# The start of a two-layer diffusion backbone kernel: squares from token rows, first unit pairs in halves, modulation groups between them

## Chip, core and metric

One core of a Trainium2 chip runs the whole kernel in one launch. The metric is the device time of one execution in microseconds (us). The kernel before was timed three times: 2114.56 us median, 2114.05 us the lowest and 2117.85 us the highest.

## What is computed

Two layers act on 256 latent tokens `x` and 256 context tokens `h`, each 1024 wide. Only the first sub-layer matters here, a half-step SwiGLU feed-forward of all 512 tokens:

```python
mx = jnp.split((jax.nn.silu(c) @ mod_w[l] + mod_b[l])[:, None, :], N_MOD, axis=-1)
mh = jnp.split((jax.nn.silu(c_ctx) @ mod_w[l] + mod_b[l])[None, None, :], N_MOD, axis=-1)
x = x + 0.5 * mx[2] * swiglu(modulate(rms_norm(x, norm_ffn1[l]), mx[0], mx[1]), ffn1_w_in[l], ffn1_w_out[l])
h = h + 0.5 * mh[2] * swiglu(modulate(rms_norm(h, norm_ffn1[l]), mh[0], mh[1]), ffn1_w_in[l], ffn1_w_out[l])
```

`rms_norm` divides a token by the root of the mean of its squares, `modulate(u, shift, scale)` is `u * (1 + scale) + shift`, and `swiglu` splits `u @ w_in` into `a` and `g` and gives `(silu(g) * a) @ w_out`. The shift and scale of a sub-layer are columns of the product of `silu(c)` with the modulation matrix `mod_w`, so the first sub-layer can't start before parts of that product exist.

## The kernel before

All activations lie channel-major in SBUF: `x` has 8 blocks (`DC`) of 128 channels by 512 tokens. Each float32 product is made of three passes (`three`, lines 1213 to 1215): high part of the weights by high part of the input, high by low, low by high. So a unit, 1024 by 128 columns of a weight matrix applied to all tokens, is 8 channel blocks of 3 matmuls of 512 columns. Weights arrive in a ring of four slots (`RING`): SP issues the DMA into `w_raw` (`load`, line 335), ScalarE copies out the rounded high part `w_hi` (`hi`, line 456), and GpSimd subtracts it to get `w_lo` (`lo`, line 424). A feed-forward step is a pair of units, one for `a` and one for `g`; `pair` (line 1217 on) runs the first two pairs channel block by channel block, both units of a block together, each block behind its semaphore `u_ready`.

The start of the program is written by hand, one block of code for each engine, and each engine works its list in order:

- **SP** loads an identity, small vectors, both token arrays (`tok_rows`, line 329), two groups of 512 columns of `mod_w` (`mod_first`, line 339, 2 MB each), the first two weight units, two more groups, then weights as slots come free. A group is called by its place in the order 0, 1, 2, 3. Groups 0 and 1 hold what channel blocks 0 to 3 need of shift and scale, groups 2 and 3 what blocks 4 to 7 need.
- **TensorE** transposes the token rows into channel blocks (`turn_x`, 32 transposes, line 1353), VectorE copies each block from PSUM to `x` (line 1006), ScalarE squares the block (`square_at`, line 471), and VectorE adds the squares into `ssq` (`add_squares`, line 840). `mean_square(0)` (line 1263) then sums over the channels, ScalarE takes the root (line 486), VectorE takes the reciprocal and writes it on diagonals (`rstd_of`, lines 855 and 856), and `spread(0)` (line 1270) brings it to all partitions.
- A modulation group goes through `mod_rounds` (matmuls, line 1283), `copy_mod` on ScalarE (line 527), `mod_turn` (4 transposes, line 1291) and `mod_extract` on VectorE (line 901). After two groups, `columns_norm` (lines 819 to 821) makes the columns `colB` (shift) and `colA` (gain times 1 + scale), once for latent and once for context tokens, each operation waiting for the one before (`link`).
- `norm(0)` runs over the channel blocks: VectorE scales (line 871), ScalarE adds the shift and rounds (`u_hi`, line 510), VectorE subtracts (`u_lo`, line 884) and raises `u_ready`. Halfway, after block 3, it waits for the groups 2 and 3, which TensorE computes inside the first `pair` after the products of block 3 (line 1245 on).
- After `norm(0)` the feed-forward proceeds in a loop of pairs. From here on TensorE also works off further modulation groups, one for two pairs: group 4 has its rounds after the first pair and its turn after the second.

Inside `pair`, the first pair is split in the middle by these lines:

```python
if first and k == 0 and kk == DC // 2 - 1:
    for G in range(2, N_START):
        mod_rounds(G)
        mod_turn(G)
```

Of the kernel before, what the change touches and what calls it, by code (L numbers as in the profile page):

```python
# [26 lines left out]
ALU = mybir.AluOpType  # L27
# [3 lines left out]
P = 128  # L31
D = 1024
# [55 lines left out]
def build(nc, t, out):  # L88
# [113 lines left out]
    rstd_col = sb("rstd_col", [P, 2 * TT])  # L202
    rrec = sb("rrec", [P, 2, 2])
# [120 lines left out]
    def _(sp):  # L324
# [23 lines left out]
        for key in order:  # L348
            ph = phases[key]
            l = key[0]  # L350
            if len(key) == 4:
# [3 lines left out]
                if part == "in":  # L355
                    def body(i, steps=2):
                        for c in range(steps):
                            if ph.g0 == 0 and c == 0 and isinstance(i, int) and i == 0:
                                continue
# [90 lines left out]
    def _(act):  # L450
# [32 lines left out]
        def root_of(k):  # L483
            n = norm_tokens(k) // P
            act.wait_ge(S("ms_ready"), k + 1)
# [47 lines left out]
        def ffn(l, f):  # L533
# [7 lines left out]
            for half in (0, 1):  # L541
# [50 lines left out]
                def body(i, tail=False):  # L592
                    for c in range(2):
# [9 lines left out]
                        if half == 1:  # L603
                            square_at(m0 + c + i * 2, DC * nxt + c + i * 2, c, c + i * 2, norm_tokens(nxt))
                            if nxt < 6:
                                first_scaled(nxt, c, i)
                turns(act, DC // 2 - 1, body)
# [7 lines left out]
        for d in range(DC):  # L615
            square_at(d, d, d % 2, d, TOK)
        root_of(0)
        for G in range(2):
            copy_mod(G)
        first_hi(order[0])  # L620
        for j in range(2):
            hi(phases[order[0]], j, 1)
        norm(0)
        for l in range(DEPTH):
# [157 lines left out]
            for m in range(DC):  # L782
# [4 lines left out]
                square_at(out_step(l, 0) + m, DC * k + m, m % 2, m, norm_tokens(k))  # L787
# [15 lines left out]
    def _(dve):  # L803
# [8 lines left out]
        def columns_norm(k, d0=0, d1=DC):  # L812

            l, w = k // 3, k % 3
            gain = vec[:, l, V_N1 + DC * w + d0:V_N1 + DC * w + d1]
            for v in range(2):
                b0, b1 = 3 * DC * w + d0, 3 * DC * w + d1
                a0, a1 = b0 + DC, b1 + DC
                link(dve.tensor_tensor(colB[:, k, v, d0:d1], modcol[:, l, v, b0:b1], vec[:, l, b0:b1], ALU.add))
                link(dve.tensor_tensor(colA[:, k, v, d0:d1], modcol[:, l, v, a0:a1], vec[:, l, a0:a1], ALU.add))  # L820
                link(dve.scalar_tensor_tensor(out=colA[:, k, v, d0:d1], in0=colA[:, k, v, d0:d1], scalar=1.0, in1=gain,
                                              op0=ALU.add, op1=ALU.mult))
# [862 lines left out]
```

## Time and profile before

| what | value |
|---|---|
| time, median of 3 | 2114.56 us |
| lowest, highest | 2114.05, 2117.85 us |
| profiled execution, first to last instruction (span) | 2110.1 us |
| TensorE busy | 2022.3 us, 96% of the span |
| VectorE, ScalarE, GpSimd busy | 851.1, 673.3, 938.2 us |
| TensorE busy in the first two of 40 slices of the span | 3 and 8 tenths; 9 in nearly all others |

The profile was taken from one execution. Its page gives the span alone for that execution; the median of the timed runs is 4.5 us above this span, which is what lies around the first and the last instruction together with the difference between executions. In the page, TensorE's matmuls are pipelined, so their durations overlap, and the distance from start to start is what counts. A transpose or a float32 matmul of two float32 inputs shows as two records.

### The profile page before, as it was taken

Reading aid. Unit: us, or ns where it says so; the run is one execution under the profiler, and the core shown is the slowest. Engines: PE = TensorE matmul, PEld = TensorE weight load, DVE = VectorE, ACT = ScalarE, POOL = GpSimd, SP = SyncE. Lnnn points to the kernel's source line nnn. Section 1 sums busy time; section 2 is a strip of 40 time slices with the busy share of each in tenths; the row PEclk is TensorE's granted clock in tenths of the full one; section 3 lists DMA queues with packets and bytes.
Section 4 is the critical chain, followed back from the end, with each engine's and each line's share of the span. In section 5 each row is a group of like instructions: output and inputs, shape, how many; then the busy total and the mean of one; then the engine's idle time right before and its main releaser. Section 6 shows DMA issues by size and latency. Waiting matters only on the chain.

```text
span 2110.1 us, 30213 instructions
## 1 busy us (share of the span) xinstructions
PE 2022.3 (96%) x10694; PEld 1648.1 (78%) x10694; DVE 851.1 (40%) x1320; ACT 673.3 (32%) x1063; POOL 938.2 (44%) x424
## 2 busy tenths in 40 slices
PE   3899999999999999999999999999999799989998
PEld 2677777887667888878877887787788667989998
DVE  5323123347763123633123454322333665673313
ACT  3222222243453223422222242222214344444333
POOL 2244434343112444444534444444434332867886
PEclk8999999999999999999999999999999899999999
DMA  8454654244112332454354236434534421654564
GB/s 287 145 188 137 214 182 160 74 115 99 49 41 60 96 102 87 124 187 135 115 163 159 73 105 213 151 102 140 171 102 115 112 72 53 187 154 140 172 181 126
DMA packets 445425, 278.98 MB, mean 132 GB/s; under 512 B 33906, under 2 KB 407148, under 8 KB 445356
## 3 DMA queue, kind: packets, MB, share of 16 engines
q1 hardware_dynamic: 401868, 206.79, 33.4%
q10 hardware_dynamic: 43360, 71.05, 10.0%
q8 instruction: 42, 0.69, 0.1%
q0 software_dynamic: 128, 0.23, 0.0%
q14 instruction: 27, 0.22, 0.0%
HBM read 276.98 MB, written 1.05 MB: 132 GB/s over the span
## 4 chain that ended last, share of the span: by engine, by line
PE 81%; issue 7%; DVE 5%; POOL 4%; ACT 1%; ACTq 1%; DMA 1%; POOLq 0%; SPq 0%; DVEq 0%
PE bank L1213 25%; PE bank L1214 24%; PE bank L1215 24%; POOL w_lo L424 4%; PE bank L1283 3%; DVE rstd L1042 1%; PE bank L1469 1%; PE bank L1522 1%; ACTq L642 1%; PE bank L1540 1%; PE bank L1291 1%; DVE u_lo L884 1%; DMA tok_rows<-in_ctx 1%; DVE tmp L871 0%; PE bank L1254 0%
## 5 line engine op out<-in xcount | busy, mean ns | idle before, releaser
L424 POOL TENSOR_TENSOR w_lo<-w_raw,w_hi 128x1024 fp32r<-128x1024 f32 (+2 forms) x412 | 935.0, 2285 | 1159.2 <-ACT w_hi L456 1159.2
L1213 PE MATMUL bank<-u_hi,w_hi 128*128 128x512 f32 (+1 forms) x2016 | 742.5, 368 | 26.5 <-DVE u_lo L884 24.0
L1214 PE MATMUL bank<-u_lo,w_hi 128*128 128x512 f32 (+1 forms) x2016 | 728.1, 361 | 0.0
L1215 PE MATMUL bank<-u_hi,w_lo 128*128 128x512 f32 (+1 forms) x2016 | 727.5, 361 | 0.0
L1213 PEld LDWEIGHTS bank<-u_hi,w_hi 128*128 128x128 f32 x2016 | 386.7, 192 | 109.0 <-issue 41.5
L456 ACT ACTIVATE w_hi<-w_raw 128x1024 fp32r<-128x1024 f32 (+2 forms) x412 | 385.7, 968 | 173.6 <-PE bank L1215 167.8
L1215 PEld LDWEIGHTS bank<-u_hi,w_lo 128*128 128x128 f32 x2016 | 386.5, 192 | 57.9
L1214 PEld LDWEIGHTS bank<-u_lo,w_hi 128*128 128x128 f32 x2016 | 387.3, 192 | 55.5 <-issue 1.7
L929 DVE TENSOR_TENSOR hf<-bank,sg 128x512 f32<-128x512 f32 (+1 forms) x85 | 53.2, 626 | 583.0 <-ACT sg L551 583.0
L1213 PE MATMUL bank<-h_hi,w_hi 128*128 128x512 f32 (+1 forms) x704 | 256.6, 365 | 3.6 <-DVE x L913 3.1
L1214 PE MATMUL bank<-h_lo,w_hi 128*128 128x512 f32 (+1 forms) x704 | 255.3, 363 | 0.0
L1215 PE MATMUL bank<-h_hi,w_lo 128*128 128x512 f32 (+1 forms) x704 | 255.2, 363 | 0.0
L551 ACT ACTIVATE sg<-bank 128x512 f32<-128x512 f32 (+1 forms) x85 | 46.4, 545 | 654.1 <-PE bank L1215 654.1
L937 DVE TENSOR_TENSOR h_lo<-hf,h_hi 128x512 f32 (+3 forms) x88 | 179.5, 2040 | 9.4
L913 DVE SCALAR_TENSOR_TENSOR x<-bank,colG,x 128x256 f32 (+1 forms) x136 | 60.6, 480 | 274.6 <-PE bank L1215 271.2
L1213 PEld LDWEIGHTS bank<-h_hi,w_hi 128*128 128x128 f32 x704 | 132.8, 189 | 28.2 <-issue 6.1
L1215 PEld LDWEIGHTS bank<-h_hi,w_lo 128*128 128x128 f32 x704 | 132.8, 189 | 20.6
L1214 PEld LDWEIGHTS bank<-h_lo,w_hi 128*128 128x128 f32 x704 | 132.9, 189 | 20.5
L471 ACT ACTIVATE sq<-x 128x512 f32<-128x512 f32 (+3 forms) x56 | 31.9, 570 | 192.5 <-DVE x L913 183.0
L1164 DVE TENSOR_TENSOR tmp<-bank,sig 128x512 f32<-128x512 f32 (+1 forms) x42 | 20.8, 552 | 154.8 <-PE bank L1215 154.8
L757 ACT ACTIVATE sig<-bank 128x512 f32<-128x512 f32 (+1 forms) x42 | 20.6, 491 | 159.9 <-PE bank L1215 159.9
L1283 PE MATMUL bank<-mod_w,sil 128*32 128x512 f32 x512 | 61.6, 598 | 0.0
(152 smaller groups left out, 1587.2 us busy)
## 6 DMA issues: line engine op xcount, KB each, us to landing
w_raw<-in_ffn_w_in SPq DMA_DIRECT2D x176, 512.0 KB, 3.8
mod_w<-in_mod_w ACTq DMA_DIRECT2D x64, 1024.0 KB, 7.2
w_raw<-in_w_in SPq DMA_DIRECT2D x68, 512.0 KB, 3.6
w_raw<-in_ffn_w_out SPq DMA_DIRECT2D x64, 384.0 KB, 3.4
w_raw<-in_ffn_w_out SPq DMA_DIRECT2D x64, 320.0 KB, 3.4
mod_first<-in_mod_w SPq DMA_DIRECT2D x4, 2048.0 KB, 14.3
w_raw<-in_w_o SPq DMA_DIRECT2D x16, 512.0 KB, 4.0
w_raw<-in_w_in SPq DMA_DIRECT2D x16, 256.0 KB, 3.6
```

The costliest lines, as they stand in the source:

```text
L424: pool.tensor_tensor(w_lo[:, slot, 0:n, :], w_raw[:, slot, 0:n, :], w_hi[:, slot, 0:n, :].bitcast(F32), ALU.subtract).then_inc(S("w_lo_rea ...
L456: act.activation(w_hi[:, slot, 0:n, :], w_raw[:, slot, 0:n, :], ACT.Copy).then_inc(S("w_hi_ready"), 1)
L471: act.activation(sq[:, par, 0:n], x[:, bass.ds(m, 1), 0:n].rearrange("p a n -> p (a n)"), ACT.Square).then_inc(S("sq_ready"), 1)
L551: act.activation(sg[:, b, 0:n], bank[:, 2 * b + 1, 0:n], ACT.Silu).then_inc(S("silu_ready"), 1)
L642: act.dma_start(dst, src).then_inc(S("bias_loaded"), 16)
L913: last = dve.scalar_tensor_tensor(out=xs, in0=bank[:, b, cols], scalar=colG[:, k, v, bass.ds(m, 1)], in1=xs, op0=ALU.mult, op1=ALU.add)
L929: dve.tensor_tensor(hf[:, b, 0:n], bank[:, 2 * b, 0:n], sg[:, b, 0:n], ALU.mult).then_inc(S("h_prod"), 1)
L937: dve.tensor_tensor(h_lo[:, bass.ds(s, 1), 0:n].rearrange("p a n -> p (a n)"), hf[:, b, 0:n], hs.bitcast(F32), ALU.subtract).then_inc(S("h ...
L1213: pe.matmul(dst, w_hi[:, slot, kk, :], hi_[:, ka, 0:n], start=start, stop=False)
L1214: pe.matmul(dst, w_hi[:, slot, kk, :], lo_[:, ka, 0:n], start=False, stop=False)
L1215: return pe.matmul(dst, w_lo[:, slot, kk, :], hi_[:, ka, 0:n], start=False, stop=stop)
L1283: last = pe.matmul(bank[32 * j:32 * j + 32, 6, :], sil[:, MK * kh + j, :], w[:, j, :], start=kh == 0, stop=kh == 1)
```

## The change

It alters the order of work up to the end of the second pair of units, the source of the squares for the first norm, and how the columns of every norm are written.

- ScalarE squares the token rows themselves (128 tokens by 1024 channels, four times) and sums each row on the way (`accum_out`). The scratch output goes to `u_lo`. The root is taken from these sums, so `mean_square(0)` and the 8 additions into `ssq` go, and TensorE's transposes write banks 0 to 2 where they wrote 4 to 6.
- SP loads the first two weight units behind group 0, and the next two behind group 1. ScalarE splits the first two units before it copies groups 0 and 1, and the next two inside `norm(0)`, each ahead of the copy of group 2 or 3.
- TensorE does the rounds of group 0 before the last two `turn_x`, and `spread(0)` behind them.
- `start_pairs` takes the place of the first two calls of `pair`: blocks 0 to 3 of pair 0 (with the groups 2 and 3 between them), blocks 0 to 3 of pair 1, blocks 4 to 7 of pair 0, the rounds of group 4, blocks 4 to 7 of pair 1, the turn of group 4.
- `columns_norm` writes both token kinds in one operation: 3 where there were 6. As no square of the first norm counts in `ssq_added` any more, later counts drop by 8, and the first turn of one loop is written out (`peel`).

```diff
@@ sync
-        for G in range(2):
-            load_first(G)
-        for j in range(2):
-            load(phases[order[0]], [(0, P, 0, DC, t["ffn1_w_in"][0].rearrange("(k p) c -> p k c", p=P)[:, :, j * D_FF:j * D_FF + P])], j, 0, 0, 2)
+        def load_early(c):
+            for j in range(2):
+                col = j * D_FF + c * P
+                load(phases[order[0]], [(0, P, 0, DC, t["ffn1_w_in"][0].rearrange("(k p) c -> p k c", p=P)[:, :, col:col + P])], j, c, 0, 2)
+
+        load_first(0)
+        load_early(0)
+        load_first(1)
+        load_early(1)
         for G in range(2, N_START):
             load_first(G)
@@ scalar
             for d in range(DC):
                 if k == 0 and d == DC // 2:
                     for G in range(2, N_START):
+                        hi(phases[order[0]], G - 2, 1)
                         copy_mod(G)
...
-        for d in range(DC):
-            square_at(d, d, d % 2, d, TOK)
-        root_of(0)
+        for a in range(2 * TT):
+            act.wait_ge(rows_loaded[a // TT], 16)
+            act.activation(u_lo[:, 2 * a:2 * a + 2, :].rearrange("p a n -> p (a n)"), tok_rows[:, a, :], ACT.Square,
+                           accum_out=row_sq[:, a:a + 1]).then_inc(S("row_sq_done"), 1)
+        act.wait_ge(S("ones_set"), 3)
+        act.wait_ge(S("row_sq_done"), 2 * TT)
+        act.activation(root[:, 0:2 * TT], row_sq[:], ACT.Sqrt, bias=eps_col[:, 0:1], scale=1.0 / D).then_inc(S("root_ready"), 1)
+        first_hi(order[0])
         for G in range(2):
             copy_mod(G)
-        first_hi(order[0])
-        for j in range(2):
-            hi(phases[order[0]], j, 1)
         norm(0)
@@ vector
-            for v in range(2):
...
-                link(dve.tensor_tensor(colB[:, k, v, d0:d1], modcol[:, l, v, b0:b1], vec[:, l, b0:b1], ALU.add))
...
+            dve.tensor_tensor(colB[:, k, :, d0:d1], modcol[:, l, :, b0:b1], both(vec[:, l, b0:b1]), ALU.add)
+            link(dve.tensor_tensor(colA[:, k, :, d0:d1], modcol[:, l, :, a0:a1], both(vec[:, l, a0:a1]), ALU.add))
+            link(dve.scalar_tensor_tensor(out=colA[:, k, :, d0:d1], in0=colA[:, k, :, d0:d1], scalar=1.0, in1=both(gain),
+                                          op0=ALU.add, op1=ALU.mult))
...
-            if d:
-                add_squares(d - 1, (d - 1) % 2, TOK)
-        add_squares(DC - 1, (DC - 1) % 2, TOK)
@@ tensor
+        def start_pairs(n):
...
+            def half_pair(c, kk0, between=()):
...
+                for kk in range(kk0, kk0 + DC // 2):
+                    pe.wait_ge(S("u_ready"), kk + 1)
+                    for j, s in enumerate(slots):
+                        last = three(bank[:, 2 * c + j, 0:n], s, kk, u_hi, u_lo, kk, n, kk == 0, kk == DC - 1)
+                        if kk == DC - 1:
+                            last.then_inc(S("w_used"), 1)
+                    for step in between[kk - kk0:kk - kk0 + 1]:
+                        step()
...
+            half_pair(0, 0, (lambda: None, second_round, third_round, lambda: mod_turn(3)))
+            half_pair(1, 0)
+            half_pair(0, DC // 2)
+            mod_rounds(BG_BASE[0, 1])
+            half_pair(1, DC // 2)
+            mod_turn(BG_BASE[0, 1])
...
-        for d in range(DC):
+        for d in range(DC - 2):
             turn_x(d)
         pe.wait_ge(S("sil_ready"), 1)
-        mean_square(0)
-        for G in range(2):
-            mod_rounds(G)
-            mod_turn(G)
-            if G == 0:
-                spread(0)
+        mod_rounds(0)
+        for d in range(DC - 2, DC):
+            turn_x(d)
+        spread(0)
+        mod_turn(0)
+        mod_rounds(1)
+        mod_turn(1)
```

How the instructions then stand, at three places. First TensorE's list at the start, up to the first product, of the kernel before (`tok_rows` are the token rows, `mod_first` the modulation groups, `rstd` the diagonals):

```order
L1353 MATMUL bank<-ident,tok_rows 128x128 x32
L1263 MATMUL bank<-ones_mean,ssq 128x1 x4
L1283 MATMUL bank<-mod_first,sil 32x512 x8
L1291 MATMUL bank<-ident,mod_part 128x128 x4
L1270 MATMUL bank<-rstd,ones_f 128x512
```

And of the changed kernel:

```order
L1391 MATMUL bank<-ident,tok_rows 128x128 x24
L1318 MATMUL bank<-mod_first,sil 32x512 x8
L1391 MATMUL bank<-ident,tok_rows 128x128 x8
L1305 MATMUL bank<-rstd,ones_f 128x512
L1326 MATMUL bank<-ident,mod_part 128x128 x4
```

The sum over channels is gone, and a group's rounds stand ahead of the last two blocks of transposes.

Second, TensorE in the first pair. In the kernel before, from the last product of channel block 3 on (with the numbers of tiles left out, a product of any block reads alike; `mod_part` is a group's copied sums):

```order
L1215 MATMUL bank<-u_hi,w_lo 128x512
L1283 MATMUL bank<-mod_first,sil 32x512 x8
L1291 MATMUL bank<-ident,mod_part 128x128 x4
L1283 MATMUL bank<-mod_first,sil 32x512 x8
L1291 MATMUL bank<-ident,mod_part 128x128 x4
L1213 MATMUL bank<-u_hi,w_hi 128x512
```

In the changed kernel, from the last product of block 1 on:

```order
L1221 MATMUL bank<-u_hi,w_lo 128x512
L1318 MATMUL bank<-mod_first,sil 32x512 x8
L1219 MATMUL bank<-u_hi,w_hi 128x512
L1220 MATMUL bank<-u_lo,w_hi 128x512
L1221 MATMUL bank<-u_hi,w_lo 128x512
```

The rounds of group 2 moved ahead of the products of block 2; its turn comes behind those, and then the rounds of group 3.

Third, ScalarE from the root to the middle of the norm, before:

```order
L486 ACTIVATE root<-bank,eps_col 128x4
L527 ACTIVATE mod_part<-bank 128x512 x2
L456 ACTIVATE w_hi<-w_raw 128x1024 x4
L510 ACTIVATE u_hi<-tmp,colB 128x256 x8
L527 ACTIVATE mod_part<-bank 128x512 x2
```

and in the changed kernel:

```order
L628 ACTIVATE root<-row_sq,eps_col 128x4
L462 ACTIVATE w_hi<-w_raw 128x1024 x2
L534 ACTIVATE mod_part<-bank 128x512 x2
L517 ACTIVATE u_hi<-tmp,colB 128x256 x8
L462 ACTIVATE w_hi<-w_raw 128x1024
L534 ACTIVATE mod_part<-bank 128x512
L462 ACTIVATE w_hi<-w_raw 128x1024
L534 ACTIVATE mod_part<-bank 128x512
```

Two of the four splits moved ahead of the copies of groups 0 and 1, the other two into the middle of the norm.

## Rows read from the trace of the kernel before

**Rows 1.** The page, part 1 (busy us, share of span) and part 5 (last: mean ns | idle).

```profile
PE 2022.3 (96%) x10694; PEld 1648.1 (78%) x10694; DVE 851.1 (40%) x1320; ACT 673.3 (32%) x1063; POOL 938.2 (44%) x424
...
L456 ACT ACTIVATE w_hi<-w_raw 128x1024 fp32r<-128x1024 f32 (+2 forms) x412 | 385.7, 968 | 173.6 <-PE bank L1215 167.8
```

**Rows 2.** Windows view, six stretches: length, busy time per engine, clock, DMA.

```profile
24.20:29.70 5.50, 5.41 (x24) 2.37 (x24) 0.87 (x2) 0.73 (x2) 0.00 (x0) 0.50 1.03 385
35.10:47.79 12.69, 0.01 (x2) 0.03 (x1) 12.22 (x14) 5.00 (x8) 9.24 (x4) 0.58 0.79 234
47.79:54.82 7.03, 7.03 (x25) 5.46 (x25) 3.88 (x10) 1.81 (x4) 0.00 (x0) 0.79 0.05 14
54.82:65.57 10.75, 5.09 (x41) 1.67 (x40) 3.95 (x15) 2.90 (x6) 0.00 (x0) 0.95 0.42 140
65.57:73.86 8.29, 8.29 (x25) 6.39 (x25) 3.98 (x10) 2.33 (x5) 0.00 (x0) 0.66 0.19 72
75.71:86.77 11.06, 11.06 (x52) 9.07 (x49) 2.87 (x3) 2.03 (x3) 3.51 (x2) 1.00 0.87 285
```

**Rows 3.** Timeline, 12 to 30 us: start, us, engine, operation, [idle before].

```profile
14.02 1.48 DVE L1006 COPY x<-bank 128x512 f32<-128x512 f32 x2 [5.23 <-PE bank L1353]
...
22.01 0.69 DVE L1006 COPY x<-bank 128x512 f32<-128x512 f32 x1
...
26.00 3.64 PE L1283 MATMUL bank<-mod_first,sil 128*32 128x512 f32 x16
```

**Rows 4.** Timeline, 31 to 48 us, the chain up to the first product.

```profile
31.81 1.92 PE L1283 MATMUL bank<-mod_first,sil 128*32 128x512 f32 x16
...
35.14 0.19 DVE L901 TENSOR_REDUCE modcol<-bank 128x8 f32<-128x32 f32 x1 [3.04 <-PE bank L1291]
...
35.42 9.24 POOL L424 TENSOR_TENSOR w_lo<-w_raw,w_hi 128x1024 fp32r<-128x1024 f32 x4 [31.25 <-ACT w_hi L456]
35.56 2.22 DVE L820 TENSOR_TENSOR colA<-modcol,vec 128x4 f32<-128x4 f32 x1
...
44.91 1.66 DVE L871 SCALAR_TENSOR_TENSOR tmp<-x,colA,bank 128x256 f32<-128x256 f32 x4
...
47.79 0.77 PE L1213 MATMUL bank<-u_hi,w_hi 128*128 128x512 f32 x1 [12.68 <-DVE u_lo L884]
```

**Rows 5.** Timeline of SP's queue: start and us of an issue.

```profile
2.56 6.99 SPq L339 DMA_DIRECT2D mod_first<-in_mod_w  x2
...
14.64 5.00 SPq L335 DMA_DIRECT2D w_raw<-in_ffn_w_in  x1
```

**Rows 6.** DMA view at the first and the last of these issues: KB, last number us to landing.

```profile
mod_first<-in_mod_w SPq DMA_DIRECT2D x1, 2048.0 KB, 15.3
...
w_raw<-in_ffn_w_in SPq DMA_DIRECT2D x1, 512.0 KB, 11.3
```

**Rows 7.** Timeline, 54 to 66 us, between the halves of the first pair.

```profile
54.82 1.92 PE L1283 MATMUL bank<-mod_first,sil 128*32 128x512 f32 x16
...
60.69 0.66 PE L1291 MATMUL bank<-ident,mod_part 128*128 128x128 f32 x4 [0.72 <-ACT mod_part L527]
...
61.61 0.16 DVE L819 TENSOR_TENSOR colB<-modcol,vec 128x4 f32<-128x4 f32 x1
...
65.57 0.80 PE L1213 MATMUL bank<-u_hi,w_hi 128*128 128x512 f32 x1 [4.23 <-DVE u_lo L884]
```

**Rows 8.** Timeline, 74 to 87 us, the second pair.

```profile
74.48 4.74 POOL L424 TENSOR_TENSOR w_lo<-w_raw,w_hi 128x1024 fp32r<-128x1024 f32 x2 [29.82 <-ACT w_hi L456]
...
75.71 0.50 PE L1213 MATMUL bank<-u_hi,w_hi 128*128 128x512 f32 x1
...
86.77 0.60 PE L1291 MATMUL bank<-ident,mod_part 128*128 128x128 f32 x4
```

**Rows 9.** Groups of VectorE instructions by line: busy us, mean ns of one.

```profile
L937 DVE TENSOR_TENSOR h_lo<-hf,h_hi 128x512 f32 x54 | 140.1, 2594 | 6.7
...
L871 DVE SCALAR_TENSOR_TENSOR tmp<-x,colA,bank 128x256 f32<-128x256 f32 x88 | 37.9, 475 | 18.3 <-PE bank L1270 18.2
```

More of the change, by code:

```diff
@@ L357, in body @@
                         for c in range(steps):
-                            if ph.g0 == 0 and c == 0 and isinstance(i, int) and i == 0:
+                            if ph.g0 == 0 and isinstance(i, int) and i == 0:
                                 continue
@@ L603, in body @@
                         if half == 1:
-                            square_at(m0 + c + i * 2, DC * nxt + c + i * 2, c, c + i * 2, norm_tokens(nxt))
+                            square_at(m0 + c + i * 2, DC * (nxt - 1) + c + i * 2, c, c + i * 2, norm_tokens(nxt))
                             if nxt < 6:
                                 first_scaled(nxt, c, i)
-                turns(act, DC // 2 - 1, body)
+                turns(act, DC // 2 - 1, body, peel=half == 1 and nxt == 1)
                 body(DC // 2 - 1, tail=True)
@@ L814, in columns_norm @@
             l, w = k // 3, k % 3
+            b0, b1 = 3 * DC * w + d0, 3 * DC * w + d1
+            a0, a1 = b0 + DC, b1 + DC
+            both = lambda cols: cols.unsqueeze(1).to_broadcast([P, 2, d1 - d0])
             gain = vec[:, l, V_N1 + DC * w + d0:V_N1 + DC * w + d1]
[L816 to L822 removed]
+            dve.tensor_tensor(colB[:, k, :, d0:d1], modcol[:, l, :, b0:b1], both(vec[:, l, b0:b1]), ALU.add)
+            link(dve.tensor_tensor(colA[:, k, :, d0:d1], modcol[:, l, :, a0:a1], both(vec[:, l, a0:a1]), ALU.add))
+            link(dve.scalar_tensor_tensor(out=colA[:, k, :, d0:d1], in0=colA[:, k, :, d0:d1], scalar=1.0, in1=both(gain),
+                                          op0=ALU.add, op1=ALU.mult))
             if k:
@@ L992, in body @@
                         mod_extract(G, *mod_plan(l, f, G))
-                turns(dve, DC // 2 - 1, body)
+                turns(dve, DC // 2 - 1, body, peel=half == 1 and nxt == 1)
                 body(DC // 2 - 1)
@@ L1244, in pair @@
                         spread(k)
-                if first and k == 0 and kk == DC // 2 - 1:
-                    for G in range(2, N_START):
-                        mod_rounds(G)
-                        mod_turn(G)
             if early:
@@ L1257, in pair, with second_round, third_round @@
                         spread(k)
+        def start_pairs(n):
+            ph = phases[order[0]]
+            def half_pair(c, kk0, between=()):
+                slots = []
+                for j in range(2):
+                    slot, g, _ = ph.at(j, c)
+                    pe.wait_ge(S("w_lo_ready"), g + 1)
+                    slots.append(slot)
+                for kk in range(kk0, kk0 + DC // 2):
[6 more added lines that the diff above has]
+                        step()
+            def second_round():
+                mod_rounds(2)
+            def third_round():
+                mod_turn(2)
+                mod_rounds(3)
+            half_pair(0, 0, (lambda: None, second_round, third_round, lambda: mod_turn(3)))
[4 more added lines that the diff above has]
+            mod_turn(BG_BASE[0, 1])
         def mean_square(k):
-            pe.wait_ge(S("ssq_added"), DC * (k + 1))
+            pe.wait_ge(S("ssq_added"), DC * k)
             for a in range(norm_tokens(k) // P):
@@ L1311, in body @@
                 def body(i):
+                    if half == 0 and not k and isinstance(i, int):
+                        start_pairs(n)
+                        return
                     with_mods = mods and not (half == 0 and k and isinstance(i, int))
@@ L1352, in turn_x @@
             for a in range(2 * TT):
-                last = pe.transpose(bank[:, 4 + d % 3, P * a:P * a + P], tok_rows[:, a, P * d:P * d + P], ident[:])
+                last = pe.transpose(bank[:, d % 3, P * a:P * a + P], tok_rows[:, a, P * d:P * d + P], ident[:])
             last.then_inc(S("x_turned"), 1)
```

15 lines of the change are left out of this document (7 added, 8 removed).

## Prediction

> **What bounds the kernel now.** I read the page first: TensorE is busy for 96% of the span [rows 1], so outside its idle stretches nothing can be won but matmul time, and the change removes next to none. The windows view says where the idle stretches lie. At the start TensorE does nothing from 35.1 to 47.8 us while VectorE is busy for 12.22 of these 12.69 us; it works for 5.09 of the 10.75 us between 54.82 and 65.57; its granted clock is 0.50 to 0.79 of full speed in the stretches behind an idle one and 1.00 from 75.71 on [rows 2]. The timeline then gives the chain to the first product at 47.79 [rows 4]: rounds of group 1 from 31.81 to 33.73, copy and turn and extract until 35.33, six tiny column operations until 44.91, scale, round and subtract until 47.79. From 75.71 on TensorE runs without a gap, and the turn of group 4 starts at 86.77 [rows 8]; the work behind it is the same in both kernels. So the question is how early the changed kernel reaches this turn, and the difference should stay to the end.
>
> **Why the columns cost 9.6 us.** The column operations read two SBUF tensors of 4 columns each. At 61.61, with GpSimd idle, one took 0.16 us [rows 7]. At 35.56, beside four splits of GpSimd that ran without a pause for 9.24 us, one took 2.22 us [rows 4], about one split (9.24 / 4 = 2.31). h_lo, with two SBUF inputs too, averages 2594 ns, but the scale operation, with one input in PSUM, 475 ns with GpSimd 44% busy [rows 1, 9]. So an operation with two SBUF inputs waits for the end of the split that runs.
> The Trainium skill ("GPSIMD Engine Reference", Specifications) says that GpSimd's SBUF interfaces are shared with VectorE, with contention when VectorE reads two SBUF inputs or uses a 2-port mode. It speaks against splitting weights earlier, and I weigh this as a rival below; without any such contention the columns would already have cost about 6 x 0.2 = 1.2 us, 8.4 us of my gain would not be there, and the time would be 2101.8. The trace agrees with this page of the Trainium skill: 2.22 us beside the splits, 0.16 without them.
>
> **The change, up to the first product.**
> - Squares: four ScalarE passes over 1024 columns; a split of that size averages 968 ns [rows 1], so about 4 us behind the rows, which are there before the first copy of x at 14.02 [rows 3]. The root is there at about 17 to 19, even at double the price. It hides behind the copies of x. The 8 additions and the sum over channels go; the last copy of x came at 22.01 [rows 3].
> - Group 0 is issued at 2.56 and lands 15.3 us later, at 17.9 [rows 5, 6]. TensorE has six blocks transposed by then. Rounds at full clock take 1.92 [rows 4], until 19.8; then two blocks, and their copies at 0.69 each end at about 21.7.
> - Diagonals (two SBUF inputs, about 0.7): units 0 and 1 are 1 MB behind group 0 and, at the 385 GB/s of rows 2, land at about 19.3 and 20.6. The first split of GpSimd runs from 20.3 to 22.6 and the diagonals wait for it, until 23.3. Spread and turn of group 0 end at about 25.
> - Group 1: up to it the queue holds exactly the bytes that it held before up to the second unit, which was issued at 14.64 and landed 11.3 later, at 25.9 [rows 5, 6]. By rate: 3.15 MB behind 17.9 at 385 GB/s gives 26.1. So the rounds of group 1, which started at 31.81, start at **25.9**. This is later than the 25 of the point above, by 1 us: the transfer is what is late next.
> - The rounds: 1.92 at full clock [rows 4], 3.64 at half clock [rows 3]. TensorE is idle for much of 21 to 25.9, and in the stretch behind the like pause before 24.2 the clock was 0.50 [rows 2]: I take 3.64, so 29.5.
> - Copy, turn, extract: 35.33 - 33.73 = 1.6. Columns: three operations at 0.2 with GpSimd idle (its two splits end at about 25.6, the next wait for the middle of the norm) = 0.6. Scale to first product: 47.79 - 44.91 = 2.9 [rows 4].
> - Sum: 25.9 + 3.6 + 1.6 + 0.6 + 2.9 = **34.6** against 47.79: 13.2 us gained.
>
> **From the first product to the turn of group 4.** Before, 86.77 - 47.79 = 39.0 us. Now, if TensorE is never starved:
> - 96 matmuls in four halves: 48 took 11.06 at full clock [rows 2], so 22.1.
> - Rounds of groups 2, 3 and 4: 3 x 1.92 = 5.8 [rows 4, 7]. Turns of 2 and 3: 0.66 at most [rows 7], less when pipelined; 0.5 each = 1.0.
> - Low clock at the start: before, the two halves of pair 0 took 7.03 and 8.29 [rows 2] against 11.06 / 2 = 5.53, so 1.5 and 2.8 lost, each after a pause. Now there is one such start: 2.1.
> - Sum **31.0**: 8.0 us gained, of which the second pause gives most.
> What hides the rest: the second half of the norm needs 65.57 - 60.69 = 4.9 from the turn of group 3 to its first product [rows 7]; the first half of pair 1 covers 5.5, a margin of only 0.6 and the 0.6 that three column operations save. If it is gone, the loss is what sticks out. Groups 2 and 3 should land at about 34.3 and 39.8 (2 MB at 385 GB/s each, 1 MB of units ahead) and are wanted at about 39 and 43. The splits of pair 1 now run inside the norm, behind u_hi of block 3: they begin about when u_lo of block 3 ends. The splits for the third pair took 5.4 from the end of pair 0 (73.86 to 79.22 [rows 2, 8]); TensorE reaches that pair 1.9 + 5.5 + 0.5 = 7.9 after it, so 2.5 us are left of a margin of 7.9.
> The later norms' columns and the written-out first turns of a loop I cost at nothing: from -0.2 to +0.2 each, one operation of 0.16 [rows 7] either way, beside matmuls.
> Turn of group 4 at 34.6 + 31.0 = 65.6, against 86.77: **21.2 us gained**. The profiled span of 2110.1 would become 2088.9; the median of the runs shown is 4.5 above the span, and 2114.6 - 21.2 = **2093.4 us**. About 0.2% (4.2 us) is what a measurement of this kernel can tell from no change.
> A second rule bears on the start. The low clock behind each pause is in rows 2. The Trainium skill ("TensorE: Matmul & The Clock Gate", What's actually happening) holds that the throttled state is the default and activity releases it, which speaks against leaving 4 us of idle time ahead of the first product. By this rule of the Trainium skill the halves start slow, as the 2.1 above has it, and the sum stays at 2093.4; with a full clock throughout them it would be 2091.3.
>
> **Rivals.**
> 1. *Forecast*, 2091 to 2096: bounds of the terms are the landing (25.0 to 27.5), the low-clock loss (1.5 to 2.8), the turns (0.4 to 0.7 each), and the position of TensorE's slow stretch. Chance 0.63.
> 2. *The clock is kind*: full speed at the rounds of group 1 (-1.7) and at the products (-2.1), so 2089.6. For it: TensorE now has rounds and transposes at 18 to 21 and turns just ahead of 25.9. Against: every pause of the old start was followed by 0.50. Chance 0.10.
> 3. *The splits hold VectorE after all*: the diagonals lose to both splits and not to one (2.3, less 1.0 of slack: +1.3), and the splits of pair 1 come late enough to meet the last u_lo and the second columns (2 x 2.3, less about 1.0 of cover: +3.6): together +4.9, so 2098.3. For it: four column operations in a row paid it [rows 4]. Against: GpSimd has two pairs of splits with a pause between, not four in a row. Chance 0.14.
> 4. *Transfers come later*: units between the groups cost the queue a pause and group 1 lands at 29 in place of 25.9, and group 3 after 43: +3 to +5, so 2096.5 to 2098.5. For it: an issue of a unit held SP for 5.00 us [rows 5]. Against: the same bytes in another order. Chance 0.10.
> 5. *Slower*: the low clock stays. 24 matmuls at half clock take 2 x 5.53, so all four halves at it add 22.1 - 2.1 = 20 and the rounds 3 x 1.72 = 5.2: 2118.6, slower by 0.19%, and 11.1 more for each pair of the loop that it also covers: 2129.7 with one. It decides from the point where the low level outlasts the third half. Rows 2 speak against it: both starts reached the full level before 24 matmuls were through. Chance 0.01.
> 6. *No change*: what is gained is lost in the third pair, because its splits are late by the whole gain; the margin of 2.5 us computed above would have to be wrong by over 20. Chance 0.02, with other mishaps that I can't price.
>
> **Numbers.** Predicted 2093.4. The range takes rivals 2, 3 and 4 in to their sums: 2089.0 to 2098.5, with cases 5 and 6 and what lies beyond the bounds left out. Faster by over 0.2%: 0.97; within 0.2%: 0.02; slower: 0.01.
>
> **What would show it.** First product at about 34.6; rounds of group 1 released by their transfer at about 25.9; no column operation over 0.3 us; the diagonals at 0.7 to 1.5 us; TensorE without a pause from the first product on; the turn of group 4 at about 65.6, and from there the same distance to the end as before. The prediction is wrong if the first product comes later than 38, if the halves wait for u_lo or w_lo, or if the third pair waits for its splits.

## The result, and the profile after

The changed kernel took 2105.86 us (median; 2102.66 to 2112.95), the kernel before on the same chip 2114.57 us (2110.66 to 2118.52). The ratio is 0.9958, 95% interval 0.9949 to 0.9967: 8.9 us faster, 0.42%, with 7.0 to 10.8 us inside the interval. (A ratio is taken over the means of all runs, so a gain read from it can differ a little from that of the medians, here 8.7.) The forecast was 21.2 us. So 12.3 us are missing, and the time lies above the range.

The profiled execution after took 2107.84 us, of which 2105.9 are span. The page's line of busy times and the timeline of the start:

```profile
PE 2032.5 (97%) x10686; PEld 1644.9 (78%) x10686; DVE 844.5 (40%) x1291; ACT 672.0 (32%) x1063; POOL 937.8 (45%) x424
```

```profile
18.07 1.92 PE L1318 MATMUL bank<-mod_first,sil 128*32 128x512 f32 x16 [0.51 <-DMA mod_first<-in_mod_w]
...
20.49 5.10 POOL L430 TENSOR_TENSOR w_lo<-w_raw,w_hi 128x1024 fp32r<-128x1024 f32 x2 [16.31 <-ACT w_hi L462]
...
22.03 1.35 DVE L865 TENSOR_TENSOR rstd<-ident,rstd_col 128x512 f32<-128x512 f32 x1
...
25.06 1.06 PE L1326 MATMUL bank<-ident,mod_part 128*128 128x128 f32 x4
...
26.37 2.28 PE L1318 MATMUL bank<-mod_first,sil 128*32 128x512 f32 x16 [0.25 <-DMA mod_first<-in_mod_w]
...
30.28 0.17 DVE L828 TENSOR_TENSOR colB<-modcol,vec 128x8 f32<-128x8 f32 x1
30.37 0.16 DVE L829 TENSOR_TENSOR colA<-modcol,vec 128x8 f32<-128x8 f32 x1
30.56 0.17 DVE L830 SCALAR_TENSOR_TENSOR colA<-colA,vec 128x8 f32<-128x8 f32 x1
...
33.64 0.47 PE L1219 MATMUL bank<-u_hi,w_hi 128*128 128x512 f32 x1 [3.62 <-DVE u_lo L893]
```

The last columns are as in [rows 3]; the name in brackets is what ended the idle time ahead. Read against [rows 4], the three column operations at 30.28, 30.37 and 30.56 take 0.17, 0.16 and 0.17 us where one took 2.22. The diagonals (`rstd`, at 22.03) take 1.35, for 0.69 without a split beside them; GpSimd's two splits run from 20.49 on, and the diagonals begin while the first is under way. The rounds of group 1 start at 26.37 and wait for their transfer. The first product is at 33.64, against 47.79.

The windows view from 18 us on (columns as in [rows 2]):

```profile
25.00:33.64 8.64, 4.06 (x26) 1.61 (x24) 3.48 (x12) 2.30 (x5) 0.59 (x1) 0.88 1.08 378
33.64:45.73 12.09, 12.09 (x65) 7.19 (x65) 4.07 (x11) 4.91 (x8) 4.74 (x2) 0.86 0.91 293
45.73:64.27 18.54, 18.54 (x91) 13.89 (x90) 10.04 (x23) 7.91 (x13) 4.74 (x2) 1.00 0.63 219
```

From the first product on TensorE has no gap: 12.09 busy of 12.09 us, 18.54 of 18.54. The turn of group 4, behind the second pair, is at 64.27:

```profile
57.42 4.74 POOL L430 TENSOR_TENSOR w_lo<-w_raw,w_hi 128x1024 fp32r<-128x1024 f32 x2 [13.29 <-ACT w_hi L462]
...
64.27 0.60 PE L1326 MATMUL bank<-ident,mod_part 128*128 128x128 f32 x4
```

In [rows 8] it was at 86.77. So **22.5 us are gained by then, and the forecast was 21.2**. But the spans of the two profiled executions differ by 2110.1 - 2105.9 = 4.2 us only, so what is missing was lost behind this point. (The medians differ by more than these two executions: the one of after lies 2.0 us above its median, and its time is 1.9 above its span; with the same 1.9 the one of before lies 2.6 below its median.) To find where, I compared the starts of the same instruction in both traces. The gain is 22.5 us up to about 180 us. In the feed-forward loop that follows it falls from 22.3 to 21.1 within 75 us, and then again and again in other stages, in small pieces: 15.0 at 857 us, 12.7 at 1248, 9.6 at 1454, 7.9 at 1637 (times of before). In the loop nothing waits. The windows view of this piece, first before, then after, from the same instruction to the same instruction:

```profile
205.00:280.00 75.00, 75.00 (x369) 56.39 (x366) 8.63 (x21) 17.54 (x22) 28.61 (x16) 1.00 0.63 205
```

```profile
182.70:258.90 76.20, 76.20 (x369) 56.48 (x366) 8.76 (x21) 17.54 (x22) 28.78 (x16) 1.00 0.63 202
```

Both hold the same 369 matmuls, TensorE is busy all the time, its clock is 1.00 in both, and one takes 1.2 us longer. A slower step with no wait and no lower clock must be in the matmuls themselves. The timeline of TensorE in the middle of a feed-forward output phase shows it. Before:

```profile
999.89 0.39 PE L1213 MATMUL bank<-h_hi,w_hi 128*128 128x512 f32 x1
1000.11 0.39 PE L1214 MATMUL bank<-h_lo,w_hi 128*128 128x512 f32 x1
1000.34 0.39 PE L1215 MATMUL bank<-h_hi,w_lo 128*128 128x512 f32 x1
...
1001.25 0.39 PE L1213 MATMUL bank<-h_hi,w_hi 128*128 128x512 f32 x1
```

After:

```profile
983.85 0.39 PE L1219 MATMUL bank<-h_hi,w_hi 128*128 128x512 f32 x1
984.08 0.40 PE L1220 MATMUL bank<-h_lo,w_hi 128*128 128x512 f32 x1
984.32 0.39 PE L1221 MATMUL bank<-h_hi,w_lo 128*128 128x512 f32 x1
...
985.25 0.39 PE L1219 MATMUL bank<-h_hi,w_hi 128*128 128x512 f32 x1
```

Six products of 512 columns (last start minus first) take 1.36 us before and 1.40 after: 226.7 ns and 233.3 ns from one to the next. The code of these products isn't touched. Groups by line and form say the same for all of them, and name which: the mean of `h` rises, that of `u` doesn't. Before, then after (busy us, mean ns):

```profile
L1214 PE MATMUL bank<-u_lo,w_hi 128*128 128x512 f32 x1408 | 553.4, 393 | 0.0
...
L1214 PE MATMUL bank<-h_lo,w_hi 128*128 128x512 f32 x528 | 205.5, 389 | 0.0
```

```profile
L1220 PE MATMUL bank<-u_lo,w_hi 128*128 128x512 f32 x1408 | 552.0, 392 | 0.0
...
L1220 PE MATMUL bank<-h_lo,w_hi 128*128 128x512 f32 x528 | 208.5, 395 | 0.0
```

The means are of overlapping durations, so the distance from start to start is the better measure: it rises for products with `h` (3 passes of 528), with `cat` and with `mg` (3 of 64 each), 1968 in all, and 1968 x 6.6 ns = 13.0 us. Products of 256 columns with the same operands (3 x 304 = 912) became a little faster, 120 to between 116 and 119 ns. Matched one by one between the two traces, the 1968 are 12.7 us slower and the 912 are 1.8 us faster: together 10.9 of the 12.3 us that are missing.

What changed for these operands is where they lie. A line of the change that the diff above doesn't show allots a new small tensor for the row sums, in front of `pad`:

```diff
+    row_sq = sb("row_sq", [P, 2 * TT])
```

It takes 32 bytes of each partition (its four numbers are 16 bytes, and each tensor begins at a multiple of 32). `h`, `cat` and `mg` are placed behind it and moved up by 32 bytes; `u_hi`, `u_lo`, `w_hi` and `w_lo` lie in front of it and stayed. Before the change `u_hi` began at byte 34816 of a partition, `w_hi` at 83968, `w_lo` at 100352, `h_hi` at 145408 and `h_lo` at 167936, all multiples of 1024. After it `h_hi` begins at 145440.

### The profile page after: what moved, and what is told of

Read it like the earlier page. It is cut to its first block, busy times and chain, and to the rows that moved or that the text cites. A ratio compares the mean times of both kernels' runs of the same rounds, so it can differ in the third digit from the quotient of the medians.

```text
span 2105.9 us, 30110 instructions
## 1 busy us (share of the span) xinstructions
PE 2032.5 (97%) x10686; PEld 1644.9 (78%) x10686; DVE 844.5 (40%) x1291; ACT 672.0 (32%) x1063; POOL 937.8 (45%) x424
## 4 chain that ended last, share of the span: by engine, by line
PE 82%; issue 7%; DVE 4%; POOL 4%; ACTq 1%; ACT 1%; SPq 1%; DMA 1%; POOLq 0%; DVEq 0%
PE bank L1219 25%; PE bank L1221 24%; PE bank L1220 24%; POOL w_lo L430 4%; PE bank L1318 3%; PE bank L1508 1%; DVE rstd L1048 1%; ACTq L651 1%; PE bank L1561 1%; PE bank L1579 1%; PE bank L1326 1%; DVE u_lo L893 1%; DMA mod_first<-in_mod_w 1%; SPq L336 1%; DVE tmp L880 0%
## 5 line engine op out<-in xcount | busy, mean ns | idle before, releaser
L477 ACT ACTIVATE sq<-x 128x512 f32<-128x512 f32 (+3 forms) x48 | 26.9, 560 | 188.3 <-DVE x L922 188.3
```

Source lines behind the costliest of these rows:

```text
L477: act.activation(sq[:, par, 0:n], x[:, bass.ds(m, 1), 0:n].rearrange("p a n -> p (a n)"), ACT.Square).then_inc(S("sq_ready"), 1)
```

## Experiments

**The theory**: the place of the operands costs what is missing. **Rivals**: the low-clock stretches at the later norms (the two traces have them at different places), or the columns and the written-out loop turns of the change. `pad` is an unused tensor behind the new one, so its length moves `h`, `cat` and `mg`, with the working tensors placed beside them, and changes no instruction.

**e1**, the changed kernel with the shift taken out:

```diff
-    sb("pad", [P, 144])
+    sb("pad", [P, 136])
```

> The changed kernel with the tensor pad 32 bytes shorter (136 columns for 144), which puts h_hi and all that is placed behind it back at the SBUF addresses of the kernel before. Address theory: products with h_hi, h_lo, cat and mg return from 233 to 234 ns start to start to 227 ns; 1968 products of 512 columns x 6.6 ns = 13.0 us come back, so the time is 21 to 23 us below the kernel before, near 2092.5. Rival (the later phases are slower because the code lies elsewhere or is in another order): the pitch stays at 233 and the time at 2106.

Measured: 2095.4 us (2089.76 to 2097.54), ratio to before 0.9901 (0.9885 to 0.9918), so 20.9 us faster than before (19.3 by the medians). The first product is at 32.43 and the turn of group 4 at 64.06, against 33.64 and 64.27 in the changed kernel. Products are at 226.7 ns again:

```profile
999.80 0.39 PE L1220 MATMUL bank<-h_lo,w_hi 128*128 128x512 f32 x1
...
1001.16 0.39 PE L1220 MATMUL bank<-h_lo,w_hi 128*128 128x512 f32 x1
```

**e2**, the kernel before with the same 32 bytes and nothing else of the change:

```diff
-    sb("pad", [P, 144])
+    sb("pad", [P, 152])
```

> The kernel before with pad 32 bytes longer, nothing else. Address theory: the out phases go from 227 to 233.3 ns, 1968 x 6.6 ns = 13.0 us, so about 2127.5. Rival (code or order): within 1 us of the kernel before, pitch 227.

Measured: 2130.32 us, ratio 1.0073 (1.0058 to 1.0088), 15.4 us slower; six products take 1.40 us:

```profile
999.82 0.40 PE L1214 MATMUL bank<-h_lo,w_hi 128*128 128x512 f32 x1
...
1001.22 0.40 PE L1214 MATMUL bank<-h_lo,w_hi 128*128 128x512 f32 x1
```

e1 and e2 settle the main cause: the shift alone slows either kernel, and without it the change brings nearly what was forecast. The place within the program agrees: in e1 the gain on the kernel before is 22.7 us at 500 us and still 24.1 at 1637, where the changed kernel has 7.9 left. The size is less well settled. The products account for 10.9 us, e1 stands 10.5 below the changed kernel by medians, and e2 lost 12.3 to 18.6. At least 1 us of e2's loss I can't name.

A second, smaller loss stays in e1: of the 24.1 us, 17.3 are left at the end of its profiled execution. The largest single piece is one stretch of the second layer's attention, with the same 270 matmuls in both. Before, then e1:

```profile
1637.00:1700.00 63.00, 51.00 (x270) 42.23 (x270) 45.66 (x75) 24.76 (x42) 23.98 (x10) 0.89 0.45 116
```

```profile
1612.87:1679.39 66.52, 51.71 (x270) 42.67 (x270) 47.08 (x75) 24.62 (x42) 23.93 (x10) 0.87 0.43 109
```

It is 3.5 us longer in e1 than before, and 4.4 in the changed kernel. It goes with the changed kernel and not with the shift: this stretch takes 63.0 to 63.8 us in the four traces of the kernel before and its variants, and 65.3 to 68.0 in all ten of the changed kernel and its variants. TensorE waits there. Which part of the change causes it is open; the written-out loop turns and the columns were in all ten.

**e3**, the changed kernel with pad 152, so that `h`, `cat` and `mg` lie 64 bytes up.

> The changed kernel with pad 32 bytes longer, so that h_hi starts 64 bytes behind its place in the kernel before. If it is the start within 64 bytes that counts, this is as fast as the version with pad shorter (about 2092.5, pitch 227). If the exact old address or a coarser unit (128 bytes and up) counts, it stays at 233 ns and 2106. Code or order as the cause: 2106 too.

Measured: 2096.74 us, ratio 0.9913 (0.9898 to 0.9928), not apart from e1. The three passes of `h` are at 229.0, 231.1 and 226.5 ns (high by high, low by high, high by low, each counted from the start of the product before it): a mean of 228.9, about a third of the loss.

```profile
999.83 0.39 PE L1220 MATMUL bank<-h_lo,w_hi 128*128 128x512 f32 x1
...
1001.20 0.39 PE L1220 MATMUL bank<-h_lo,w_hi 128*128 128x512 f32 x1
```

**e4**, the kernel before, with `h_lo` 32 bytes up behind a gap (and `sg`, `hf` and `mod_w`, which lie behind it), and `h_hi` where it was:

```diff
         h_hi = place(st, "h_hi", [P, FH, TOK], F32R)
+        place(st, "gap_lo", [P, 8])
         h_lo = place(st, "h_lo", [P, FH, TOK], F32R)
```

> The kernel before with 32 bytes between h_hi and h_lo, so that h_lo (with sg, hf and mod_w) moves alone. Address theory: only the product with h_lo slows, one of three, to 233 or 234 ns, and the two with h_hi stay at 227: 528 x 6.6 ns = 3.5 us, about 2118. If a pair of tensors must lie alike, all three change. Rival (code or order): no change.

Measured: 2123.46 us, ratio 1.0038 (1.0023 to 1.0053). All three passes are slower, at 230.2, 231.7 and 233.1 ns, though two of them read only `h_hi`, which didn't move; from the start of a high by low to that of the next high by high, with no moved operand in either, it is 230.2. `cat` and `mg` stay at 227. I had thought that each product pays for its own operand, and that is wrong: neighbours in the queue pay too. One reading is that the start of a product overlaps the weight load or the end of the one next to it; no run here shows that.

**e5**, e1 with `h` 128 bytes up, `cat` 96 and `mg` 192 (gaps of 32, 24 and 24 elements ahead of them):

```diff
+        place(st, "gap_h", [P, 32])
...
+        place(st, "gap_cat", [P, 24])
...
+            place(st2, "gap_mg", [P, 24])
```

> The changed kernel with pad 136 and gaps so that h_hi and h_lo start 128 bytes, cat 96 bytes and mg 192 bytes behind their places in the kernel before. Seen so far (ns start to start at 512 columns, mean of the three passes): 226.7 at the old place, 233.3 at 32 bytes, 228.9 at 64. If a place within 128 bytes counts, h at 128 is at 227, cat at 96 at about 233 like 32, mg at 192 at 229 like 64. If every offset from the old place slows it, h too is above 228. If a start at a multiple of 64 is enough on its own, all but cat are at 227.

Measured: 2102.63 us in one run. `h` is at 233.0 ns, `cat` at 232 to 236, `mg` at 233.2, `u` at 227. So 96, 128 and 192 bytes cost as much as 32.

**e6**, the changed kernel with the weights moved up as well, and the pad cut so that the rest stays:

```diff
+    sb("gap_w", [P, 8])
     w_hi = sb("w_hi", [P, RING, 8, P], F32R)
...
-    sb("pad", [P, 144])
+    sb("pad", [P, 128])
```

> The changed kernel with w_hi and w_lo 32 bytes behind their places and all of u, h, cat and mg at the old ones. If it is the start of the moving tensor by itself that counts, all products stay at 227 ns. If it is where the weights lie against the moving tensor, all products slow to 230 or more, those with u too, and the kernel by up to (3936 + 1968) x 6.6 ns = 39 us.

Measured: 2122.3 us in one run. Now `u`, which had always been at 227 ns, is at 233:

```profile
300.05 0.40 PE L1220 MATMUL bank<-u_hi,w_hi 128*128 128x512 f32 x1
...
301.45 0.40 PE L1220 MATMUL bank<-u_hi,w_hi 128*128 128x512 f32 x1
```

Since `h` has moved with the pad cut too, it lies back at its place of before and only the weights are 32 bytes up; all of its products are at 233. The time is 26.9 us above e1's median, less than the 39 at most that was expected (the expectation counts 3936 products of `u`; the traces hold 4224, and these slow by 5.4 ns and not 6.6).

**e10**, the changed kernel with `u`, weights, `h`, `cat` and `mg` all 32 bytes up (a gap of 8 ahead of `u_hi`, pad 136):

> The changed kernel with u, w_raw, w_hi, w_lo, h, cat and mg all 32 bytes behind their places in the kernel before. If only the place of the weights against the moving tensor counts, all products are back at 227 ns and the time is near 2095. If each tensor's own start counts, all products are at 230 ns or more and the time near 2122 or above.

Measured: 2102.09 us in one run, and every product of 512 columns is at 227 ns:

```profile
999.99 0.39 PE L1222 MATMUL bank<-h_hi,w_lo 128*128 128x512 f32 x1
...
1001.35 0.39 PE L1222 MATMUL bank<-h_hi,w_lo 128*128 128x512 f32 x1
```

With e6 and e10 it is clear that no tensor has a bad place by itself: what counts is the place of the weights against that of the other operand. The time of e10 isn't that of e1 although its products are. In the windows view of 25.1 to 42.2 us, e1 first:

```profile
25.10:42.20 17.10, 12.35 (x62) 6.90 (x66) 7.36 (x21) 6.61 (x12) 3.03 (x2) 0.80 1.06 372
```

```profile
25.10:42.20 17.10, 11.46 (x41) 5.82 (x43) 7.37 (x21) 5.07 (x10) 2.78 (x2) 0.50 1.09 353
```

The granted clock was 0.50 throughout in e10, 0.80 in e1, and TensorE came through 41 matmuls where e1 did 62. That covers 4.0 us at the turn of group 4 (68.08 against 64.06); 3.5 more come behind it. It is a single execution, so whether its places cause that is open. But e3's profiled execution shows the same at the start, a clock of 0.50 from 25 to 33 us and a first product at 35.21, and it was the slowest of e3's five (2102.71 us, median 2096.74), so one run can't tell a place's effect from it.

**e11**, e1 with `h` 512, `cat` 256 and `mg` 1024 bytes up (gaps of 128, 64 and 192 elements):

> The version with pad 136, with h 512 bytes, cat 256 bytes and mg 1024 bytes behind their places. Seen: 233 ns at 32, 96, 128 and 192 bytes, 229 at 64. In the kernel before all operand tensors start at multiples of 1024 bytes. If 1024 is the unit, mg is at 227 and the other two at 229 to 233. If 256 is the unit, all three are at 227. If 512, cat alone is slow.

Measured: 2090.18 us in one run, all products at 227 ns. So 32, 96, 128 and 192 bytes cost 6.6 ns a product, 64 bytes a third of it, and 256, 512 and 1024 nothing.

The other four runs take the parts of the change one by one. They rest on e1, as in the changed kernel itself the shift hides a part of everything.

**e12**, e1 with the splits of units 0 and 1 behind the copies of the groups, as before the change:

```diff
-        first_hi(order[0])
         for G in range(2):
             copy_mod(G)
+        first_hi(order[0])
```

> The version with pad 136, with ScalarE's first two splits behind the copies of groups 0 and 1, as in the kernel before. GpSimd's splits then run from about 29.5 to 34 and the first product waits for both and for u_lo, which meets them: 2.5 to 3.5 us later than at 32.4, so 2098 to 2099. Rival (early splits only cost VectorE its diagonals, 0.7 us): no change, or 0.7 us sooner.

Measured: 2097.07 us, ratio 0.9922 (0.9905 to 0.9938). By time the interval overlaps e1's, so the runs alone don't decide it. In the trace the turn of group 4 comes 4.2 us later than in e1. The timeline shows why:

```profile
29.92 4.64 POOL L430 TENSOR_TENSOR w_lo<-w_raw,w_hi 128x1024 fp32r<-128x1024 f32 x2 [25.73 <-ACT w_hi L462]
29.95 2.34 DVE L829 TENSOR_TENSOR colA<-modcol,vec 128x8 f32<-128x8 f32 x1
32.33 2.26 DVE L830 SCALAR_TENSOR_TENSOR colA<-colA,vec 128x8 f32<-128x8 f32 x1
...
37.49 0.77 PE L1219 MATMUL bank<-u_hi,w_hi 128*128 128x512 f32 x1 [7.89 <-DVE u_lo L893]
```

`colA` is written twice, and each time it ends a moment after a split does: 2.34 and 2.26 us, for 0.16 and 0.17 in the changed kernel.

**e8**, the reverse: the kernel before with only its splits moved ahead of the copies of groups 0 and 1. The rival was that the column chain costs its length whatever GpSimd does.

```diff
+        first_hi(order[0])
         for G in range(2):
             copy_mod(G)
-        first_hi(order[0])
```

> The kernel before with one thing moved: ScalarE splits the first two units ahead of the copies of groups 0 and 1 and the other two behind them, as before. If VectorE's column operations took 2.2 us because GpSimd's splits ran beside them, they take 0.2 us here, since units 2 and 3 land at 37.7 and 39.2; the first product comes 5 to 8 us sooner (some u_lo may meet the later splits), 2107 to 2110. Rival (the chain of links costs it, whoever runs): the column operations keep 2.2 us and the time stays at 2114.6.

Measured: 2108.32 us against 2114.31, ratio 0.9973 (0.9962 to 0.9984). In the timeline:

```profile
37.92 0.17 DVE L820 TENSOR_TENSOR colA<-modcol,vec 128x4 f32<-128x4 f32 x1
...
39.36 4.93 POOL L424 TENSOR_TENSOR w_lo<-w_raw,w_hi 128x1024 fp32r<-128x1024 f32 x2 [6.84 <-ACT w_hi L456]
...
41.61 2.97 DVE L884 SCALAR_TENSOR_TENSOR u_lo<-tmp,colB,u_hi 128x256 fp32r<-128x256 f32 x2 [1.05 <-ACT u_hi L510]
...
44.72 0.76 PE L1213 MATMUL bank<-u_hi,w_hi 128*128 128x512 f32 x1 [7.26 <-DVE u_lo L884]
```

All six column operations took 0.16 or 0.17 (one is shown), though they are chained as before, and in the trace of before four of them took 2.22 to 2.27, as this one:

```profile
37.81 2.27 DVE L821 SCALAR_TENSOR_TENSOR colA<-colA,vec 128x4 f32<-128x4 f32 x1
```

So the rival falls. But only 3.1 us of the some 9 came through, as the two later splits now ran beside `u_lo`, of which two took 2.97 us (0.88 in e12). The wait had moved; in the changed kernel the later splits begin at 37.82, after the `u_lo` of the first half, and it doesn't come back. So the time came out as expected and the first product did not (5 to 8 us sooner): at the turn of group 4 the trace is 2.5 us ahead, and the interval of the time gives 3.4 to 8.0.

**e9**, e1 with the squares taken from `x` and summed by VectorE and TensorE, as before:

```diff
-            act.activation(u_lo[:, 2 * a:2 * a + 2, :].rearrange("p a n -> p (a n)"), tok_rows[:, a, :], ACT.Square,
-                           accum_out=row_sq[:, a:a + 1]).then_inc(S("row_sq_done"), 1)
...
+        for d in range(DC):
+            square_at(d, d, d % 2, d, TOK)
+        root_of(0)
...
+        mean_square(0)
         spread(0)
```

> The version with pad 136, but the squares are taken from x block by block again, added into ssq and summed over the channels on TensorE (ahead of the spread), as in the kernel before; the order is otherwise the changed one. The row squares are worth what the diagonals then come later than group 1's transfer: ssq is done at about 24, the root at 26, the spread at 28, and rounds of group 1 start 2 us later than at 26.4. So about 2 us over 2095.4, near 2097.5. If the squares bounded the start, it is 4 us or more; if they are hidden, under 1.

Measured: 2095.33 us, ratio 0.992 (0.9898 to 0.9942), an interval that overlaps e1's: by time alone it is not decided whether this part brings anything. In the trace the first product comes 4.4 us later than in e1 and the turn of group 4 3.5 us later. The spread, which needs the diagonals, starts at 26.84, and the rounds of group 1 behind it at 29.70, 4.2 later than in e1, where 2 us were expected:

```profile
26.84 2.08 PE L1304 MATMUL bank<-rstd,ones_f 128*128 128x512 f32 x2 [1.29 <-DVE rstd L861]
...
29.70 2.16 PE L1317 MATMUL bank<-mod_first,sil 128*32 128x512 f32 x16
```

**e7**, e1 with the two pairs whole, and the groups 2 and 3 in the middle of the first:

```diff
-            half_pair(0, 0, (lambda: None, second_round, third_round, lambda: mod_turn(3)))
-            half_pair(1, 0)
+            half_pair(0, 0, (lambda: None, lambda: None, lambda: None, both_groups))
             half_pair(0, DC // 2)
             mod_rounds(BG_BASE[0, 1])
+            half_pair(1, 0)
```

> The version with pad 136 (at the old addresses), but pair 0 whole with groups 2 and 3 in its middle, then group 4's rounds, then pair 1, as in the kernel before. If TensorE's second pause returns, the turn of group 4 comes 7 to 8.5 us later and the time is 2102 to 2104. Rival (halves only move the wait): within 2 us of 2095.4.

Measured: 2102.67 us, ratio 0.9941 (0.9923 to 0.9959), apart from e1 by 8.5 us (7.3 by the medians). The second half of the norm takes 50.55 - 46.28 = 4.27 us from the turn of group 3 to its first product, and nothing covers it:

```profile
46.28 0.66 PE L1331 MATMUL bank<-ident,mod_part 128*128 128x128 f32 x4 [0.72 <-ACT mod_part L534]
...
50.55 0.76 PE L1219 MATMUL bank<-u_hi,w_hi 128*128 128x512 f32 x1 [3.62 <-DVE u_lo L893]
```

## Why the prediction was wrong

**The step that failed** is the end of its first part: that the work behind the turn of group 4 "is the same in both kernels" and that "the difference should stay to the end". The instructions are the same; their operands lie 32 bytes elsewhere, and 1968 products are 6.6 ns slower each. The cause is shown by e1 and e2. A second, smaller loss sits in the same step: 4.4 us in the stretch at 1637 us. That it belongs to the changed kernel is shown, which part of the change causes it is open. The slower products had no term in the sum, no rival and no place in the range, which took bounds only from the start of the program.

**The steps before it held within 1.4 us each.** The turn of group 4 came at 64.27, forecast 65.6, and e1, the change without the shift, took 2095.4 us where the sum gave 2093.4. Part of that closeness is luck: e1's turn of group 4, at 64.06, was 1.5 us better than the sum, and the loss at 1637 took 3.5 the other way. By terms:

- Rounds of group 1: released by their transfer, at 26.37 for 25.9. Their margin was thinner than worked out: the turn of group 0 started at 25.06 and lasted 1.06, where I had it over at 25, so it ended 0.25 us ahead of the rounds.
- These rounds took 2.28 us and not 3.64: the first half of rival 2 in the main, and the largest single miss in this part (1.4 us). The clock from 25.00 to 33.64 was 0.88. That the pause ahead was short doesn't explain it. With the same list of instructions and the same idle time ahead, these rounds took 1.92 in e1 and 3.64 in e3, so which clock they get varies from one execution to another, and a forecast from one trace can't settle it:

```profile
25.53 1.92 PE L1318 MATMUL bank<-mod_first,sil 128*32 128x512 f32 x16 [1.11 <-DMA mod_first<-in_mod_w]
```

```profile
26.13 3.64 PE L1318 MATMUL bank<-mod_first,sil 128*32 128x512 f32 x16 [1.09 <-DMA mod_first<-in_mod_w]
```

- Diagonals: 22.03 + 1.35 = 23.38, forecast 23.3, and for the stated reason, the end of a split.
- Copy, turn, extract 1.6, from 28.65 to 30.25 (forecast 1.6); columns 0.45 (0.6), none over 0.3; scale to first product 2.88 (2.9).
- First product to the turn of group 4: 30.63 for 31.0, with no pause and one slow start, as the windows show (0.86, then 1.00). The order in halves is worth 6.5 us at the turn of group 4, against the 8.0 that the forecast gave to this stretch with its low clock and smaller terms.
- Third pair: its two splits run from 57.42 to 62.16, 2.1 us ahead of the turn of group 4, with no wait behind it (forecast 2.5 of margin).
- Columns of later norms and written-out turns: costed at nothing. All ten traces that have them lose 2 to 5 us against the trace of before in the stretch at 1637; no run takes them by themselves, so neither is shown to be the cause.
- The distance from span to time, taken as 4.5 us: within one execution it is 1.8 to 1.9 (2107.84 less 2105.9). The rest was the difference between executions. It doesn't change the forecast, which goes from median to median.

The Trainium skill ("GPSIMD Engine Reference", Specifications) says that VectorE instructions with two SBUF inputs contend with GpSimd for SBUF interfaces. The runs agree: 2.34 and 2.26 us beside splits in e12, 0.16 and 0.17 without them, and the operation with one input in PSUM (`tmp`) isn't held: 475 ns in the trace of before, both for the 32 that start beside a split and for the 56 that don't.

The rivals: 3 (splits hold VectorE after all) and 4 (late transfers) did not occur, 5 and 6 neither. The gain that went missing looks in time like rival 6, lost behind the start; its mechanism, late splits in the third pair, is not what happened.

**What the working left out.** It followed instructions, their order and their waits, and took for granted that an untouched product costs what it cost. A tensor was added, so operands moved; that had to be named as a risk and a rival, though the trace of before, in which all these operands begin at multiples of 1024 bytes, could not have given its size.

## What to carry to other kernels

When a change adds or drops even a small tensor, look at which operands of the inner products it shifts, and keep the distance between weights and moving operand a multiple of 256 bytes with a pad where the products have 512 columns, as the runs here bear out. When a gain at the start isn't there at the end, compare untouched inner loops between the traces, start to start, before looking for waits. Of short VectorE operations with two SBUF inputs, ask what GpSimd runs at that time: four of them cost 9.0 us before, about as much as four splits (9.24). In e8 moving two of the splits brought 5.7 us, and more may be had if the place that they move to is free too; a run that only makes the operations fewer was not made.

## What the chip showed beside this

- The distance between 512-column products depends on the place of their two operands against each other: 226.7 ns at multiples of 256 bytes, 228.9 in the mean at 64, 233 at 32, 96, 128 and 192. The Trainium skill ("TensorE: Matmul & The Clock Gate", Wait — 56ns, not 53.3ns?) gives 215.7 ns back to back for 512 columns at full clock; here even the best place stays 11 ns above that, and the measurement decides.
- With 256 columns it goes the other way: 120 ns at the aligned place, 116 to 119 at 32 bytes, 114 at 192 (`mg` in e5). A version that gives each form of product its better place was not tried. Shifts under 32 bytes weren't tried either, and what in the memory or the engine makes the difference is open.
- A neighbour's place counts: in e4 products of which no operand had moved went from 227 to 230.2 and 233.1 ns.
